# Latent attention: sums of squares of a pair of heads as rows in three column blocks of one PSUM bank, then turned; query features by one product with a table

## The chip, the cores and the metric

The kernel runs on one core of one Trainium2 chip, in one launch. The metric is the device time of that core in microseconds. Before the change it is 1613.94 us, the median of three runs (1613.84 to 1614.01).

## What is computed

Two transformer blocks on 512 tokens of width 1024, in float32. The second has a state-space branch and a latent-attention branch; the change lies in the latter. Cut to that branch, with the normalisation that the change is about:

```python
def rms_norm(x, g):
    xf = x.astype(jnp.float32)
    xf = xf * lax.rsqrt(jnp.mean(xf * xf, axis=-1, keepdims=True) + NORM_EPS)
    return (xf * g.astype(jnp.float32)).astype(x.dtype)

def mla_mixer(q_a, kv_a, k_rope_raw, q_a_norm_g, w_uq, kv_a_norm_g, w_ukv, q_norm_g, k_norm_g, cos, sin):
    q = (rms_norm(q_a, q_a_norm_g) @ w_uq).reshape(b, l, 16, 96)
    kv = (rms_norm(kv_a, kv_a_norm_g) @ w_ukv).reshape(b, l, 16, 64 + 64)
    k_nope, v = jnp.split(kv, [64], axis=-1)
    k_rope = jnp.broadcast_to(k_rope_raw[:, :, None, :], (b, l, 16, 32))
    k = jnp.concatenate([k_nope, k_rope], axis=-1)
    q, k = rms_norm(q, q_norm_g), rms_norm(k, k_norm_g)
    q = jnp.concatenate([q[..., :64], apply_rope(q[..., 64:], cos, sin)], axis=-1)
    k = jnp.concatenate([k[..., :64], apply_rope(k[..., 64:], cos, sin)], axis=-1)
    return blocked_causal_attention(q, k, v)        # softmax(q k^T / sqrt(96)), causal
```

## The kernel before, in words

The kernel is written by hand, engine by engine: each engine has one block of code whose order is the order of its queue, and engines wait for each other's semaphores. Dense products are split into a high and a low part (fp32r) and take three products each (L800 to L802). Weights come in chunks of 512 KB through a ring of four slots: SyncE loads w_raw, ScalarE makes w_hi (L1491), GpSimd makes w_lo (L660), TensorE uses them, and a slot is split again when its old chunk was used. ScalarE's splits stand at fixed places of its queue (split_weights, after).

The sixteen heads go through in eight pairs p. The loop over `heads` has eight steps i a pair, one for each block of 128 queries of each of the two heads, on every engine. In a step TensorE forms the logits of the block three ahead (head_logits, L1347), two of eight k-steps of a gate tile (column_tile of mix_gate, L800 to L802, which fills TensorE while others work), and turns the softmax of the block at hand (head_turn, L1356, which writes a bank that ScalarE copies to turned_x, L2061); every fourth step forms values (pair_values, L1368). VectorE scales the logits and takes the maximum (head_max, L2862) and divides by the sum (head_scaled, L2870, L2871); ScalarE takes the exponential (head_probs, L2053).

Beside this the next pair is prepared. Bank 1 takes the query products (project_query), bank 2 the keys of both heads (project_keys), then their sums of squares, then the spread roots:

- ScalarE squares the queries into sq_q (L2028, one buffer, which the sums must have left) and the keys into sq_k (L2032), and copies the keys to k_raw (L2038).
- VectorE makes the query features in four operations a head (query_features, L2807 to L2814): the 64 plain rows times a gain, two rotary parts, and their sum, into q_s. Even and odd heads lie in different rows of q_s, with zero rows between.
- TensorE sums the squares with the squares as the stationary side and a column of ones as the moving side (query_sums, L1319, and key_sums, L1327), four products of 128 tokens each, so that the sums stand as columns, one token to a partition.
- VectorE takes the roots from these columns (head_roots, L2823 to L2844) and widens those of the keys into r_wide; TensorE spreads them as rows into bank 2 (key_spread, L1335), and VectorE makes the keys (head_keys, L2851, L2852).

Where they stand in the loop on TensorE: project_keys and the first project_query at step 0, the second project_query and the first query_sums at step 1, key_sums and the second query_sums at step 2, key_spread at step 4 ahead of the gate's products. The first pair's stand before the loop, between products of last_out.

All mix_gate tiles use bank 0. A tile takes four steps; at steps 0 and 4 a new one is opened, and the opening waits until ScalarE has read the last:

```python
def open_bank(t):
    if t["before"]:
        e, n = t["before"]
        pe.wait_ge(freed[e], n)
```

ScalarE reads it as gm (mix_gate, L2046) at the head of its steps 0 and 4, behind head_turned and the weight split of step 3.

Of the kernel before, what the change touches and what calls it, by code (L numbers as in the profile page):

```python
# [220 lines left out]
def build(nc, a, out):  # L221
# [4 lines left out]
    with ctx:  # L226
# [199 lines left out]
        v_tok_ready = sem("v_tok_ready")  # L426
# [60 lines left out]
        sq_q = at("sq_q", 168, [P, S])  # L487
# [8 lines left out]
        in_half = at("in_half", 207.1875, [P, 2])  # L496
# [96 lines left out]
        head_sums = sem("head_sums")  # L593
        k_ready = sem("k_ready")
# [140 lines left out]
        def _(pe):  # L735
# [567 lines left out]
            def rope_sums():  # L1303

                pe.wait_ge(krope_sq, 1)
                for ti in range(NT):
                    mm = pe.matmul(bank[7][:, ti:ti + 1], sq_q[NOPE:QK, ti * P:(ti + 1) * P],
                                   ones[NOPE:QK, 0:1], start=True, stop=True)
                mm.then_inc(krope_summed, 1)

            def query_sums(h):

                p, s = divmod(h, 2)
                pe.wait_ge(head_sq, 3 * p + (3 if s else 1))
                if not s:
                    pe.wait_ge(head_sq, 3 * p + 2)
                    pe.wait_ge(act_freed, st["head_k"][p]["freed"][1])
                for ti in range(NT):
                    mm = pe.matmul(bank[2][:, s * NT + ti:s * NT + ti + 1], sq_q[:, ti * P:(ti + 1) * P],  # L1319
                                   ones[:, 0:1], start=True, stop=True)  # L1320
                mm.then_inc(head_sums, 1)

            def key_sums(p):

                pe.wait_ge(head_sq, 3 * p + 2)
                for ti in range(NT):
                    mm = pe.matmul(bank[2][:, 2 * (NT + ti):2 * (NT + ti) + 2], sq_k[:, ti * P:(ti + 1) * P],  # L1327
                                   in_half[:, :], start=True, stop=True)
                mm.then_inc(head_sums, 1)
# [73 lines left out]
            for n, (h, ti) in enumerate(heads):  # L1403
                p, i = divmod(n, 8)
                more = 2 * p + 2 < XH
                if n + 3 < len(heads):
                    head_logits(n + 3)
# [3 lines left out]
                if more and i == 4:  # L1411
                    key_spread(p + 1)
# [56 lines left out]
        def _(act):  # L1469
# [548 lines left out]
            act.activation(sq_q[NOPE:QK, :], small2[NOPE:QK, :], ACT.Square).then_inc(krope_sq, 1)  # L2018
# [4 lines left out]
            def query_squares(h):  # L2023
                p, s = divmod(h, 2)
                tile_done(st["head_q"][h])
                if h:
                    act.wait_ge(head_sums, 3 * p + (1 if s else 0))
                act.activation(sq_q[0:QK, :], bank[1][0:QK, :], ACT.Square).then_inc(head_sq, 1)  # L2028

            def key_squares(p):  # L2030
                tile_done(st["head_k"][p])
                act.activation(sq_k[:, :], bank[2][:, :], ACT.Square).then_inc(head_sq, 1)  # L2032

            def key_features(p):
# [3 lines left out]
                act.activation(k_raw[:, :], bank[2][:, :], ACT.Copy, scale=k_gain[:, 0:1]).then_inc(act_freed, 1)  # L2038

# [32 lines left out]
            query_squares(1)  # L2072
            split_weights(st["ssd_out"][7]["parts"][0][0])
# [7 lines left out]
            for n, (h, ti) in enumerate(heads):  # L2081
# [123 lines left out]
        def _(dve):  # L2205
# [592 lines left out]
            link(dve.memset(sq_q[QK:P, :], 0.0))  # L2798
# [3 lines left out]
            def query_features(h, part):  # L2802

                b, r0 = bank[1], 64 * (h % 2)
                if part == 0:
                    dve.wait_ge(head_sq, 3 * (h // 2) + (3 if h % 2 else 1))
# [382 lines left out]
```

## Time and profile before

| | |
|---|---|
| median of three runs | 1613.94 us |
| the profiled execution's own time | 1614.17 us |
| its span | 1612.4 us |
| TensorE products, busy | 1590.4 us, 99% |
| VectorE, busy | 1046.4 us, 65% |
| ScalarE, busy | 742.1 us, 46% |
| GpSimd, busy | 661.0 us, 41% |
| latent attention in the span | about 905 to 1160 us |

PE is TensorE, DVE is VectorE, ACT is ScalarE, POOL is GpSimd, SP is SyncE. The span is the time from the first to the last instruction, the profiled execution's own time lies 1.8 us above it. Ends of TensorE's products are modelled and overlap the start of the next one. A float32 product is shown as two records, an fp32r or bf16 product and a float32 transpose as one.

### The profile page before, as it was taken

How to read it: one execution, taken by the hardware profiler on the slowest of the kernel's cores; microseconds unless marked ns; L12 is line 12 of the kernel's file. 1: busy time of each engine (PE TensorE's matmuls, PEld its weight loads, DVE VectorE, ACT ScalarE, POOL GpSimd, SP SyncE). 2: the span in 40 equal slices, each digit the busy share in tenths (PEclk: the TensorE clock that was granted, in tenths of full speed). 3: DMA queues.
4: the chain of work that ended last, by engine and by line, in shares of the span. 5: the costliest groups of instructions: out<-in, count | busy, mean ns of one | idle time of the engine just before them, and what ended most of it. 6: DMA issues, size and time to landing. Idle time of an engine off the chain costs nothing.

```text
span 1612.4 us, 22129 instructions
## 1 busy us (share of the span) xinstructions
PE 1590.4 (99%) x7779; PEld 1264.7 (78%) x7779; DVE 1046.4 (65%) x1684; ACT 742.1 (46%) x1287; POOL 661.0 (41%) x307
## 2 busy tenths in 40 slices
PE   7999999999999999999999999999999999999999
PEld 6688767777888888777778877777788888888887
DVE  6699586677436877777775078878586765566100
ACT  5423465565345555555553255454534443434220
POOL 4344563333454245244464332222254354444442
PEclk9999999999999999999999999999999999999999
DMA  6243322214333135211123322121333233333331
GB/s 213 79 118 95 89 79 66 66 53 143 92 105 105 53 113 166 78 54 53 53 62 95 91 69 63 53 66 53 112 97 100 79 105 93 102 91 103 93 98 59
DMA packets 40364, 143.39 MB, mean 89 GB/s; under 512 B 4494, under 2 KB 5166, under 8 KB 39894
## 3 DMA queue, kind: packets, MB, share of 16 engines
q1 hardware_dynamic: 37600, 131.96, 27.3%
q10 hardware_dynamic: 2678, 10.27, 1.9%
q8 instruction: 56, 0.92, 0.2%
q14 instruction: 30, 0.25, 0.0%
HBM read 137.63 MB, written 4.58 MB: 88 GB/s over the span
## 4 chain that ended last, share of the span: by engine, by line
PE 84%; issue 9%; DVE 3%; POOL 3%; ACT 1%; DMA 0%; POOLq 0%; DVEq 0%; ACTq 0%
PE bank L800 18%; PE bank L802 18%; PE bank L801 18%; PE bank L1463 4%; PE bank L1462 4%; PE bank L1461 4%; POOL w_lo L660 2%; PE bank L1347 2%; PE bank L851 1%; PE bank L852 1%; PE bank L853 1%; PE bank L1368 1%; PE bank L1356 1%; PE bank L1254 1%; PE bank L1260 1%
## 5 line engine op out<-in xcount | busy, mean ns | idle before, releaser
L660 POOL TENSOR_TENSOR w_lo<-w_raw,w_hi 128x1024 fp32r<-128x1024 f32 x241 | 592.7, 2463 | 915.7 <-ACT w_hi L1491 778.4
L800 PE MATMUL bank<-u_hi,w_hi 128*128 128x512 f32 x768 | 323.6, 421 | 0.8 <-ACT gm L2046 0.8
L1491 ACT ACTIVATE w_hi<-w_raw 128x1024 fp32r<-128x1024 f32 x197 | 207.3, 1056 | 210.5 <-PE bank L802 169.2
L802 PE MATMUL bank<-u_hi,w_lo 128*128 128x512 f32 x768 | 300.6, 391 | 0.0
L801 PE MATMUL bank<-u_lo,w_hi 128*128 128x512 f32 x768 | 299.7, 390 | 0.0
L800 PEld LDWEIGHTS bank<-u_hi,w_hi 128*128 128x128 f32 x768 | 144.5, 188 | 43.1 <-issue 13.5
L802 PEld LDWEIGHTS bank<-u_hi,w_lo 128*128 128x128 f32 x768 | 144.1, 188 | 31.4
L801 PEld LDWEIGHTS bank<-u_lo,w_hi 128*128 128x128 f32 x768 | 144.7, 188 | 30.4 <-issue 2.4
L1461 PE MATMUL bank<-u_hi,w_hi 128*128 128x512 f32 x288 | 112.0, 389 | 0.0
L1462 PE MATMUL bank<-u_lo,w_hi 128*128 128x512 f32 x288 | 112.0, 389 | 0.0
L1463 PE MATMUL bank<-u_hi,w_lo 128*128 128x512 f32 x288 | 112.0, 389 | 0.0
L3047 DVE TENSOR_TENSOR h_res<-h_res,bank 128x512 f32<-128x512 f32 x8 | 5.5, 688 | 107.1 <-PE bank L802 107.1
L800 PE MATMUL bank<-act_hi,w_hi 128*128 128x512 f32 x176 | 68.5, 389 | 0.0
L801 PE MATMUL bank<-act_lo,w_hi 128*128 128x512 f32 x176 | 68.5, 389 | 0.0
L802 PE MATMUL bank<-act_hi,w_lo 128*128 128x512 f32 x176 | 68.5, 389 | 0.0
L2623 DVE SCALAR_TENSOR_TENSOR taps<-bank,vecs,taps 128x511 f32<-128x511 f32 (+2 forms) x72 | 53.8, 748 | 19.4 <-ACT taps L1898 17.6
L2061 ACT COPY turned_x<-bank 128x128 f32<-128x128 f32 (+3 forms) x64 | 27.1, 424 | 82.7 <-PE bank L1356 82.7
L1462 PEld LDWEIGHTS bank<-u_lo,w_hi 128*128 128x128 f32 x288 | 54.1, 188 | 11.3
L1461 PEld LDWEIGHTS bank<-u_hi,w_hi 128*128 128x128 f32 x288 | 54.1, 188 | 11.2
L1463 PEld LDWEIGHTS bank<-u_hi,w_lo 128*128 128x128 f32 x288 | 54.1, 188 | 11.2
L3003 DVE SCALAR_TENSOR_TENSOR ffn_g<-bank,vecs,ffn_g 128x511 f32<-128x511 f32 x22 | 16.5, 748 | 55.2 <-ACT ffn_g L2131 55.2
L800 PE MATMUL bank<-y_hi,w_hi 128*128 128x512 f32 x128 | 50.8, 397 | 0.0
(486 smaller groups left out, 3416.0 us busy)
## 6 DMA issues: line engine op xcount, KB each, us to landing
w_raw<-weights SPq DMA_DIRECT2D x243, 512.0 KB, 3.6
xt<-x_t SPq DMA_DIRECT2D x8, 256.0 KB, 6.3
hank<-bias_dram ACTq DMA_DIRECT2D x8, 256.0 KB, 4.7
xt<-x_t ACTq DMA_DIRECT2D x1, 2048.0 KB, 8.9
h_dram<-h_res ACTq DMA_DIRECT2D x1, 2048.0 KB, 7.7
h_res<-h_dram ACTq DMA_DIRECT2D x1, 2048.0 KB, 7.4
out<-h_res SPq DMA_DIRECT2D x8, 256.0 KB
p_val<-p_t ACTq DMA_DIRECT2D x1, 512.0 KB, 11.1
```

Source lines behind the costliest of these rows:

```text
L660: pool.tensor_tensor(w_lo[:, j, :], w_raw[:, j, :], w_hi[:, j, :].bitcast(F32), ALU.subtract).then_inc(w_lo_ready, 1)
L800: pe.matmul(o, hi, xh, start=(i == 0), stop=False)
L801: pe.matmul(o, hi, xl, start=False, stop=False)
L802: mm = pe.matmul(o, lo, xh, start=False, stop=(i == n - 1))
L1347: pe.matmul(bank[3 + n % 3][:, 0:W], q_s[:, h % 4, ti * P:W], k_s[:, h % 4, 0:W], start=True, stop=True).then_inc(x_logits, 1)
L1461: pe.matmul(bank[j][:, :], hi, xh, start=(k == 0), stop=False)
L1462: pe.matmul(bank[j][:, :], hi, xl, start=False, stop=False)
L1463: mm = pe.matmul(bank[j][:, :], lo, xh, start=False, stop=(k == KD - 1))
L1491: act.activation(w_hi[:, c % RING, :], w_raw[:, c % RING, :], ACT.Copy).then_inc(w_hi_ready, 1)
L2061: act.copy(turned_x[h % 2][ti][:, :], bank[6][:, 0:(ti + 1) * P]).then_inc(x_turned_out, 1)
L2623: ins = dve.scalar_tensor_tensor(acc[:, back:S], b[:, 0:S - back], w(n - 1 - back), acc[:, back:S], ALU.mult, ALU.add)
L3003: step(dve.scalar_tensor_tensor(acc[:, 1:S], b[:, 0:S - 1], up_vec("ffn_conv_w", 12 * g + (3 * j + 1)), acc[:, 1:S], ALU.mult, ALU.add), n)
```

## The change

The sums of squares of a pair are formed with the squares as the moving side: three products of 512 columns put them as rows into bank 2, 32 rows for each query (by_query, each row the same sum) and 32 for each of the two keys (by_key, 64 rows in one product). ScalarE copies the bank to sq_k (rows_copied), and four transposes bring it back as columns; VectorE reads one column of each block of 32. Squares of queries have three buffers, so that the second no longer waits for the first one's sums.

The query features are one product of the whole bank with the table trig, into which gain, cosine and sine are put beforehand; the rotary halves stay unsummed in rows 64 to 127 and the keys carry the rotary part twice, so that the logits sum them. The sum of squares therefore counts rows 64 to 127 half (by_query is 0.5 there). No rows of q_s and k_s need to be zero.

In the loop, head_rows stands at step 2, head_columns at step 3, key_spread at step 4 but behind the gate's products, and the logits of step 5 behind that step's gate products. On VectorE the roots stand behind the maximum of step 3, and both heads' keys together behind that of step 4.

```diff
-            def query_sums(h):
-
-                p, s = divmod(h, 2)
-                pe.wait_ge(head_sq, 3 * p + (3 if s else 1))
-                if not s:
-                    pe.wait_ge(head_sq, 3 * p + 2)
-                    pe.wait_ge(act_freed, st["head_k"][p]["freed"][1])
+            def head_rows(p):
+
+                pe.wait_ge(head_sq, 3 * p + 3)
+                pe.wait_ge(act_freed, st["head_k"][p]["freed"][1])
+                for s in range(2):
+                    pe.matmul(bank[2][32 * s:32 * s + 32, :], by_query[:, :], sq_q[s and (2 if p else 1)][:, :],
+                              start=True, stop=True)
+                pe.matmul(bank[2][64:P, :], by_key[:, :], sq_k[:, :], start=True, stop=True).then_inc(head_sums, 1)
+
+            def head_columns(p):
+
+                pe.wait_ge(sums_copied, p + 1)
                 for ti in range(NT):
-                    mm = pe.matmul(bank[2][:, s * NT + ti:s * NT + ti + 1], sq_q[:, ti * P:(ti + 1) * P],
-                                   ones[:, 0:1], start=True, stop=True)
-                mm.then_inc(head_sums, 1)
...
+                    mm = pe.transpose(bank[2][:, ti * P:(ti + 1) * P], sq_k[:, ti * P:(ti + 1) * P], ident[:, :])
+                mm.then_inc(sums_turned, 1)
...
-            query_sums(0)
-            column_tile(last_out, of_y, part=(9, 12))
-            key_sums(0)
-            query_sums(1)
-            column_tile(last_out, of_y, part=(12, 16))
+            column_tile(last_out, of_y, part=(9, 11))
+            head_rows(0)
+            column_tile(last_out, of_y, part=(11, 14))
+            head_columns(0)
+            column_tile(last_out, of_y, part=(14, 16))
...
-                if n + 3 < len(heads):
+                if n + 3 < len(heads) and not (more and i == 5):
                     head_logits(n + 3)
...
-                if more and i == 4:
-                    key_spread(p + 1)
                 last = n + 1 == len(heads)
                 if more:
                     column_tile(st["mix_gate"][2 * p + 1 + i // 4], of_u2, part=(i % 4 * 2, i % 4 * 2 + 2))
...
                     project_query(2 * p + 3)
-                    query_sums(2 * p + 2)
+                if more and i == 5:
+                    head_logits(n + 3)
                 if more and i == 2:
-                    key_sums(p + 1)
-                    query_sums(2 * p + 3)
+                    head_rows(p + 1)
+                if more and i == 3:
+                    head_columns(p + 1)
+                if more and i == 4:
+                    key_spread(p + 1)
                 head_turn(n)
...
-                if h:
-                    act.wait_ge(head_sums, 3 * p + (1 if s else 0))
-                act.activation(sq_q[0:QK, :], bank[1][0:QK, :], ACT.Square).then_inc(head_sq, 1)
+                if p:
+                    act.wait_ge(head_sums, p)
+                act.activation(sq_q[s and (2 if p else 1)][:, :], bank[1][:, :], ACT.Square).then_inc(head_sq, 1)
...
+            def rows_copied(p):
+
+                act.wait_ge(head_sums, p + 1)
+                act.copy(sq_k[:, :], bank[2][:, :]).then_inc(sums_copied, 1)
...
                 if more and i == 2:
                     query_squares(2 * p + 3)
+                    rows_copied(p + 1)
                 head_turned(n)
...
+            link(dve.tensor_copy(rope[96:P, :], rope[64:96, :]))
+            link(dve.memset(trig[0:64, :], 1.0))
+            link(dve.tensor_scalar(trig[:, :], trig[:, :], gain("q_g", 0, P), None, ALU.mult))
...
-                    dve.tensor_scalar(q_s[r0:r0 + 64, h % 4, :], b[0:64, :], gain("q_g", 0, 64), None, ALU.mult)
-                    link(dve.scalar_tensor_tensor(rope[96:P, :], b[96:P, :], gain("q_g", 96, P), trig[96:P, :], ALU.mult,
-                                                  ALU.mult))
...
+                free(dve.tensor_tensor(q_s[:, h % 4, :], bank[1][:, :], trig[:, :], ALU.mult))
...
-                dve.wait_ge(head_sums, 3 * p + 3)
+                dve.wait_ge(sums_turned, p + 1)
...
-                if more and i == 4:
-                    head_keys(2 * p + 2)
                 if n + 1 < len(heads):
                     head_scaled(n + 1)
+                if n + 3 < len(heads):
+                    head_max(n + 3)
                 if more and i == 3:
                     head_roots(p + 1)
-                if n + 3 < len(heads):
-                    head_max(n + 3)
...
                     if i == 4:
+                        head_keys(2 * p + 2)
                         head_keys(2 * p + 3)
```

How it moves TensorE's instructions, at two places. The first is step 2 of a pair: the last of the gate's products, then the sums, then the turning of the softmax (L1356, now L1354). Before, and then with the change:

```order
L802 MATMUL bank<-u_hi,w_lo 128x512
L1327 MATMUL bank<-in_half,sq_k 128x2 x4
L1319 MATMUL bank<-ones,sq_q 128x1 x4
L1356 MATMUL bank<-squares_f,probs_x 128x128 x2
L1347 MATMUL bank<-k_s,q_s 128x512
```

```order
L804 MATMUL bank<-u_hi,w_lo 128x512
L1318 MATMUL bank<-sq_q_200,by_query 32x512
L1318 MATMUL bank<-sq_q_202,by_query 32x512
L1320 MATMUL bank<-sq_k,by_key 64x512
L1354 MATMUL bank<-squares_f,probs_x 128x128 x2
L1345 MATMUL bank<-k_s,q_s 128x512
```

Eight small products became three of 512 columns, and the four of step 1 are gone too.

The second is the end of step 3 and step 4: the turning of step 3, the logits (L1347, now L1345), key_spread (L1335, now L1333) and the gate's products (L800 to L802, now L802 to L804), of which the first opens a new tile. Before, and then with the change:

```order
L1356 MATMUL bank<-squares_f,probs_x 128x128 x2
L1347 MATMUL bank<-k_s,q_s 128x512
L1335 MATMUL bank<-squares_f,r_wide_207 128x128 x2
L1335 MATMUL bank<-squares_f,r_wide_208 128x128 x2
L800 MATMUL bank<-u_hi,w_hi 128x512
L801 MATMUL bank<-u_lo,w_hi 128x512
```

```order
L1326 MATMUL bank<-squares_f,sq_k 128x128 x4
L1354 MATMUL bank<-squares_f,probs_x 128x128 x2
L1345 MATMUL bank<-k_s,q_s 128x512
L802 MATMUL bank<-u_hi,w_hi 128x512
L803 MATMUL bank<-u_lo,w_hi 128x512
L804 MATMUL bank<-u_hi,w_lo 128x512
L802 MATMUL bank<-u_hi,w_hi 128x512
L803 MATMUL bank<-u_lo,w_hi 128x512
L804 MATMUL bank<-u_hi,w_lo 128x512
L1333 MATMUL bank<-squares_f,r_wide_209 128x128 x2
L1333 MATMUL bank<-squares_f,r_wide_210 128x128 x2
```

key_spread went behind the six gate products, and the four transposes of the sums stand ahead of the turning.

ScalarE in steps 2 to 4, with the semaphores that each instruction waits for: the squares, the turned blocks (L2061, now L2068), the softmax, the weight split (L1491) and the gate's reading (L2046, now L2053). Before, and then with the change:

```order
L2028 ACTIVATE sq_q<-bank 96x512 [waits head_sums,dense_done]
L2061 COPY turned_x_190<-bank 128x256 [waits x_sum,x_turn]
L2053 ACTIVATE probs_x,x_cols<-probs_x,x_cols 128x384 [waits x_max]
L2061 COPY turned_x_194<-bank 128x256 [waits x_sum,x_turn]
L1491 ACTIVATE w_hi<-w_raw 128x1024 [waits dense_done,w_landed2]
L2046 ACTIVATE gm<-bank,half_b 128x512 [waits gates_used,dense_done]
```

```order
L2028 ACTIVATE sq_q_202<-bank 128x512 [waits head_sums,dense_done]
L2045 COPY sq_k<-bank 128x512 [waits head_sums]
L2068 COPY turned_x_190<-bank 128x256 [waits x_sum,x_turn]
L2060 ACTIVATE probs_x,x_cols<-probs_x,x_cols 128x384 [waits x_max]
L2068 COPY turned_x_194<-bank 128x256 [waits x_sum,x_turn]
L1491 ACTIVATE w_hi<-w_raw 128x1024 [waits dense_done,w_landed0]
L2053 ACTIVATE gm<-bank,half_b 128x512 [waits dense_done]
```

One copy came in ahead of the turned block of step 2; the split and the gate's reading stand as they did.

## Rows read from the trace of the kernel before

**Rows 1.** The page: busy time of each engine.
```profile
PE 1590.4 (99%) x7779; PEld 1264.7 (78%) x7779; DVE 1046.4 (65%) x1684; ACT 742.1 (46%) x1287; POOL 661.0 (41%) x307
```

**Rows 2.** Windows, one pair: from:to, length, busy us (instructions) by engine, clock, DMA.
```profile
1033.21:1061.22 28.01, 27.65 (x173) 22.01 (x175) 23.32 (x61) 14.30 (x35) 7.17 (x3) 1.00 0.20 57
```

**Rows 3.** Timeline of TensorE, sums of one pair: start us, us, engine, line, operation.
```profile
1038.33 0.95 PE L1319 MATMUL bank<-ones,sq_q 128*128 128x1 f32 x8
1039.14 0.31 PE L1356 MATMUL bank<-squares_f,probs_x 128*128 128x128 f32 x1
...
1041.33 0.95 PE L1327 MATMUL bank<-in_half,sq_k 128*128 128x2 f32 x8
1042.13 1.03 PE L1319 MATMUL bank<-ones,sq_q 128*128 128x1 f32 x8
1043.03 0.41 PE L1356 MATMUL bank<-squares_f,probs_x 128*128 128x128 f32 x2
```

**Rows 4.** Timeline of TensorE, steps 3 to 6 of the same pair.
```profile
1045.52 0.38 PE L1356 MATMUL bank<-squares_f,probs_x 128*128 128x128 f32 x2
1045.74 1.02 PE L1347 MATMUL bank<-k_s,q_s 128*128 128x512 f32 x2
1047.12 1.16 PE L1335 MATMUL bank<-squares_f,r_wide 128*128 128x128 f32 x8 [0.36 <-DVE r_wide L2841]
1048.04 0.47 PE L800 MATMUL bank<-u_hi,w_hi 128*128 128x512 f32 x1
...
1052.77 0.39 PE L1347 MATMUL bank<-k_s,q_s 128*128 128x128 f32 x2
```

**Rows 5.** Timeline of TensorE, step 0 of the first pair in the loop.
```profile
951.91 0.39 PE L801 MATMUL bank<-u_lo,w_hi 128*128 128x512 f32 x1
952.14 0.40 PE L802 MATMUL bank<-u_hi,w_lo 128*128 128x512 f32 x1
952.78 0.50 PE L800 MATMUL bank<-qn_hi,w_hi 128*128 128x512 f32 x1 [0.24 <-DVE q_s L2814]
```

**Rows 6.** Chain that ended last, step 3 of a pair: start us, us, what.
```profile
1043.44 0.86 PE bank L1347 x2
```

**Rows 7.** Timeline of TensorE: values of the first attention; spreads of the scan.
```profile
207.25 2.38 PE L958 MATMUL bank<-turned,att_v 128*64 128x512 f32 x16
209.55 0.50 PE L800 MATMUL bank<-u_hi,w_hi 128*128 128x512 f32 x1
...
667.75 0.39 PE L1121 MATMUL bank<-a_rows,minus_b 3*128 3x512 bf16 x2
667.97 0.38 PE L1125 MATMUL bank<-a_rows,ones_b 3*128 3x512 bf16 x2
668.28 0.40 PE L1136 MATMUL bank<-a_rows,ones_b 3*64 3x512 bf16 x2
```

**Rows 8.** Timeline of ScalarE at that place; then gm and gate, last pair.
```profile
1045.94 0.37 ACT L2061 COPY turned_x<-bank 128x256 f32<-128x256 f32 x1 [1.48 <-PE bank L1356]
1046.21 1.06 ACT L1491 ACTIVATE w_hi<-w_raw 128x1024 fp32r<-128x1024 f32 x1
1047.16 0.68 ACT L2046 ACTIVATE gm<-bank,half_b 128x512 f32<-128x512 f32 x1
...
1141.97 0.69 ACT L2046 ACTIVATE gm<-bank,half_b 128x512 f32<-128x512 f32 x1
...
1142.71 0.50 PE L800 MATMUL bank<-u_hi,w_hi 128*128 128x512 f32 x1 [0.83 <-ACT gm L2046]
```

**Rows 9.** Timeline of VectorE at that place: the roots, the first key.
```profile
1044.62 0.17 DVE L2823 TENSOR_SCALAR root_half<-bank 128x8 f32<-128x8 f32 x1
...
1046.57 0.49 DVE L2841 COPY r_wide<-r_qk 128x256 f32<-128x256 f32 x2
...
1048.32 0.68 DVE L2851 TENSOR_TENSOR k_s<-k_raw,bank 64x512 f32<-64x512 f32 x1 [0.38 <-PE bank L1335]
```

**Rows 10.** Groups of VectorE, 905 to 1165: busy us, mean ns, idle before.
```profile
L2814 DVE TENSOR_TENSOR q_s<-bank,rope 32x512 f32<-32x512 f32 x16 | 11.0, 688 | 0.6
```

More of the change, by code:

```diff
@@ L486, in build @@
         k_s = at("k_s", 64, [P, 4, S])
-        sq_q = at("sq_q", 168, [P, S])
+        sq_q = [at(f"sq_q{i}", kb, [P, S]) for i, kb in enumerate((168, 164, 132))]
         sq_k = at("sq_k", 166, [P, S])
@@ L2797, in _, with query_features @@
             link(dve.tensor_tensor(rope[64:96, :], rope[64:96, :], rope_2[64:96, :], ALU.add))
-            link(dve.memset(sq_q[QK:P, :], 0.0))
-            dve.sem_inc(latent_consts, 1)
[L2802 to L2806, printed above, removed]
-                    dve.tensor_scalar(q_s[r0:r0 + 64, h % 4, :], b[0:64, :], gain("q_g", 0, 64), None, ALU.mult)
-                    link(dve.scalar_tensor_tensor(rope[96:P, :], b[96:P, :], gain("q_g", 96, P), trig[96:P, :], ALU.mult,
-                                                  ALU.mult))
-                else:
-                    link(dve.scalar_tensor_tensor(b[64:96, :], b[64:96, :], gain("q_g", 64, 96), trig[64:96, :],
-                                                  ALU.mult, ALU.mult))
-                    r1 = 32 if h % 2 else 64
-                    free(dve.tensor_tensor(q_s[r1:r1 + 32, h % 4, :], b[64:96, :], rope[96:P, :], ALU.add))
+            link(dve.tensor_copy(rope[96:P, :], rope[64:96, :]))
+            link(dve.memset(trig[0:64, :], 1.0))
+            link(dve.tensor_scalar(trig[:, :], trig[:, :], gain("q_g", 0, P), None, ALU.mult))
+            for half in range(2):
+                r = slice(64 * half, 64 * half + 64)
+                dve.memset(by_query[r, :], 0.5 if half else 1.0)
+                dve.memset(by_key[r, 32 * half:32 * half + 32], 1.0)
+                ins = dve.memset(by_key[r, 32 - 32 * half:64 - 32 * half], 0.0)
+            link(ins)
+            dve.sem_inc(latent_consts, 1)
+            def query_features(h):
+                dve.wait_ge(head_sq, 3 * (h // 2) + (3 if h % 2 else 1))
+                free(dve.tensor_tensor(q_s[:, h % 4, :], bank[1][:, :], trig[:, :], ALU.mult))
             def head_roots(p):
@@ L2846, in head_keys @@
             def head_keys(h):
[L2848 removed]
+                r0 = 64 * (h % 2)
                 dve.wait_ge(rk_spread, h // 2 + 1)
                 dve.wait_ge(act_freed, st["head_k"][h // 2]["freed"][1])
[L2851 to L2852 removed]
+                dve.tensor_tensor(k_s[0:64, h % 4, :], k_raw[r0:r0 + 64, :], bank[2][r0:r0 + 64, :], ALU.mult)
+                dve.tensor_tensor(k_s[64:P, h % 4, :], rope[64:P, :], bank[2][r0:r0 + 64, :],
                                   ALU.mult).then_inc(k_ready, 1)
@@ L2890, in _ @@
             dve.sem_inc(latent_consts, 1)
-            for x in (q_s, k_s):
-                for h in range(4):
-                    r0 = 0 if h % 2 else QK
-                    ins = dve.memset(x[r0:r0 + 32, h, :], 0.0)
-            link(ins)
             dve.wait_ge(krope_summed, 1)
```

45 lines of the change are left out of this document (19 added, 26 removed).

## The prediction

> **What bounds the kernel now.** I read the page first: TensorE is busy for 1590.4 of 1612.4 us [rows 1]. Then the stretches, one pair of latent-attention heads at a time: of a pair's 28.01 us TensorE works 27.65, VectorE 23.32, ScalarE 14.30 and GpSimd 7.17 [rows 2]. So only what changes TensorE's own work, or its few waits, changes the time. In the timeline of such a pair the places that the change touches are the sums of squares [rows 3] and the stretch from step 3 into step 4, where TensorE waits for VectorE's roots before key_spread [rows 4].
>
> TensorE's rows have modelled ends, some 0.16 us past the point at which the next product can start: a 512-column fp32r product is shown as 0.39 to 0.40 us, and its successor starts 0.23 us after it [rows 5]. So I reckon from start to start.
>
> **The change part by part.**
>
> *Sums of squares, eight pairs.* Before, twelve small products a pair: four for the first query take 1039.14 - 1038.33 = 0.81 us, and four for the keys with four for the second query 1043.03 - 1041.33 = 1.70 us, in all 2.51 us [rows 3]. They go. In their place stand three products of 512 columns (head_rows) and four transposes (head_columns). A transpose costs 0.10 us more for each further one (0.31 us for one, 0.41 for two [rows 3]); four make 0.4. A float32 product of 512 columns takes 0.86 us of the chain, its two records together [rows 6]. Nothing in the trace has three blocks of unlike width, so I bound the three from both sides:
> - One after another: 3 x 0.86 + 0.2 = 2.78 us.
> - All at once: 0.86 + 0.2 = 1.06 us. That products into different column halves do run together the values of the first attention show: eight float32 products into alternating halves, 512, 384, 256 and 128 columns for each of two heads, take 209.55 - 207.25 = 2.30 us [rows 7]. One after another they would be 2560 columns, 4.30 us; two at a time 2.15 us, and 0.15 us is left for going in and out.
> - The value I take lies between: the two query products (32 columns wide each) together, then, after the pipe has emptied, the key product (64 wide): 0.1 + 0.86 + 0.1 + 0.86 + 0.1 = 2.0 us. The nearest rows for a change of width: two pairs of the same form start 0.22 us apart (667.75, 667.97), the next pair, 64 wide instead of 128, 0.31 us after them (668.28) [rows 7]: a change of width costs a gap, and every pair in this trace that overlaps has equal widths.
>
> So 2.0 + 0.4 = 2.4 against 2.51: -0.11 us a pair (ends: -1.05 and +0.67). The Trainium skill, page TensorE: Matmul & The Clock Gate, section Part 3: Packing small matmuls, has three 32-wide blocks of 512 columns run 2.38 times as fast as one after another; by that figure the three would take 2.58 / 2.38 = 1.08 us, an estimate from the page. No run here shows it yet; it would be the end "all at once", and is a rival below.
>
> *key_spread moves behind the mix-gate products of step 4, seven pairs.* This is the part that I expect to decide. There is one bank for all mix_gate tiles; step 4 opens a new tile and must wait until ScalarE has copied the last one out (gm). Before, key_spread stood ahead of it: TensorE starts the turning of step 3 at 1045.52, the logits at 1045.74, is through with them at 1046.60, waits 0.52 us for the roots, starts key_spread at 1047.12 and the gate at 1048.04 [rows 4]. ScalarE meanwhile takes the turned block (1045.94), splits a weight chunk (1046.21) and reads the gate tile from 1047.16 to 1047.84 [rows 8]. The gate found its bank free, with only 0.2 us to spare. In the change the gate products follow the logits at once, and ScalarE's chain is the same, since it hangs on the turning of step 3. How a gate waits for gm the last pair shows: gm 1141.97 + 0.69, gate at 1142.71, 0.05 us later [rows 8]. So the gate can start 1047.84 + 0.04 - 1045.52 = 2.36 us after the turning, TensorE is there after 1046.60 - 1045.52 = 1.08 us, and stands 1.28 us. The old 0.52 us goes: the roots take from 1044.62 to 1047.06, 2.44 us [rows 9], begin some 0.2 us after the turning of step 3 (the four transposes stand just ahead of it, and ScalarE's answer to a turning comes 0.42 us after its start [rows 4, 8]), and are done 2.64 us after it; TensorE comes to key_spread after 2.36 + 6 x 0.23 = 3.74 us. Net +0.76 us a pair.
>
> Behind key_spread, VectorE makes both heads' keys in one run, four operations of 0.69 us, and the logits of step 6 need the last. Before, they began 1.20 us after key_spread's start (1048.32 [rows 9] against 1047.12 [rows 4]); 1.20 + 4 x 0.69 = 3.96 us. TensorE got there 1052.77 - 1047.12 = 5.65 us after key_spread's start [rows 4], with the gate of step 4 in between; without its six products 4.27 us. No wait, by 0.3 us; if VectorE is late, 0.3 us a pair at most, and I put that into the range.
>
> *ScalarE.* One copy of 512 columns more a pair, about 0.6 us (sq_k), behind a wait for head_rows. The turning of step 2 and the softmax of step 3 queue behind it; TensorE's turning of step 3 comes 0.2 + 0.86 + 6 x 0.23 + 0.4 = 2.8 us after head_rows (turning, logits, gate, transposes), and three operations of at most some 0.7 us, like those of [rows 8], fit into that. Hidden, at 14.30 of 28.01 us busy [rows 2]; if that cover went, each late 0.1 us of ScalarE would lengthen the gate's wait by as much. In front of the loop the copy holds the split of one weight chunk up by some 3 us, at a place where GpSimd and TensorE do not yet need it.
>
> *VectorE.* Four operations a query, the cheapest of 0.69 us [rows 10], become one like it: at least 3 x 0.69 = 2.1 us less a head, 33 us in all. TensorE waits for none of them but once: project_query of the first loop pair starts at 952.78 instead of 952.14 + 0.23, 0.41 us [rows 5]. That goes. The rest is idle time of an engine with 4.7 us of it a pair already. The table, the rope copy and the memsets are made where VectorE stands idle before the heads. No DMA is added or moved, and neither GpSimd's nor SyncE's order changes.
>
> *Sum:* seven pairs in the loop x (-0.11 + 0.76) = +4.55; the first pair, summed outside it, -0.11; the first projection -0.41. Together +4.0 us on the profiled execution's 1614.17 us, which lies 0.23 us above the median of the runs, so **1617.9 us** by that median of 1613.94.
>
> **The rivals.** 0.2% of the time, 3.2 us, is about what a measurement of this kernel can tell from no change.
> - *All three column blocks run at once.* For it: overlapping halves, row 207.25 [rows 7]. Against it: the unlike widths, and the gap at each change of form. Then 1.46 us instead of 2.51 a pair: 7 x (-1.05 + 0.76) - 1.05 - 0.41 = -3.5, so 1610.4 us. This is the other side, and decides where the key product starts within 0.1 us of the queries' instead of 0.9 us after them. The Trainium skill's page named above gives this case.
> - *The gate does not wait.* ScalarE would have to be through with gm 1.28 us earlier than its queue had it in every pair before. Against it: the split of 1.06 us lies between the turned block and gm, in the new order as in the old [rows 8]. Then only a wait of some 0.2 us before key_spread is left of the old 0.52: 7 x (-0.11 - 0.32) - 0.52 = -3.5, also 1610.4 us.
> - *Nothing overlaps.* The three products take 2.78 us: 7 x (0.67 + 0.76) + 0.67 - 0.41 = +10.3, so 1624.2 us. Against it: 2.30 instead of 4.30 us [rows 7].
> - *The freed VectorE time pays.* If TensorE's rows hid waits for VectorE, up to 33 us would come off. Against it: 0.36 us of TensorE's 28.01 us a pair is all that it stands still, and the one wait named there is for the roots [rows 2, 4].
>
> **How the numbers follow.** The forecast (queries together, keys after them, gate waits) gets 0.55; all at once 0.24; the gate not waiting 0.08; nothing overlapping 0.08; others 0.05. The forecast's own range is 1616 to 1620.5: 0.2 us a pair either way in the gate's wait or the gaps, and late keys at the upper end. The range for eight times in ten must take in the case of all at once and reaches from 1609.5 to 1621.0. Slower by over 0.2% is the forecast less its lower edge, and nothing overlapping: 0.57. The two cases at 1610.4 lie on the border of 0.2%, so I halve them: faster 0.20, and with the forecast's lower edge 0.23 for no change.
>
> **What would show it.** In the changed profile: head_rows' second query product starting with the first, the key product about 0.9 us later, the turning behind them some 2.0 us after the first; a wait of TensorE's gate line for gm, seven times, about 1.1 us each as modelled ends show it (0.16 less than by starts); none for r_wide; a pair of about 28.7 us instead of 28.01; VectorE some 4 us less busy a pair. The forecast is wrong if that gate wait is missing, or if the three products start together.

## The result, and the profile after

The changed kernel takes **1626.16 us** (median of six runs, 1625.97 to 1626.30), the kernel before in the same session 1613.97 us (six runs, 1613.65 to 1615.48). The ratio is 1.0074, with a 95% interval from 1.0064 to 1.0084: slower by 12.2 us, where 1617.9 was forecast and 1621.0 was the upper end of the range. Now and then a run of most of these kernels comes out 1.5 to 1.9 us longer, at a mean clock of 0.999 instead of 1.000; a median can fall on either side of that, and e9's falls on the longer side.

The page's first line of the changed kernel, which answers to [rows 1]:

```profile
PE 1591.4 (98%) x7667; PEld 1248.5 (77%) x7667; DVE 1014.7 (62%) x1632; ACT 745.6 (46%) x1295; POOL 660.6 (41%) x307
```

TensorE works as long as before, within 1 us, VectorE 31.7 us less, and the span is 12.1 us longer (1624.5 against 1612.4). So nothing was added to the work; TensorE stands still more. The view of waits names where, over the stretch of the heads (line, what it waited for, us in total, times, longest):

```profile
PE bank L802 <- ACT gm L2053: 8.8, 8, 1.1
PE bank L1333 <- DVE r_wide L2852: 5.5, 7, 0.8
```

The first is the gate that was forecast: seven waits of 1.1 us, and the one of the last pair that was there before. The second was forecast to vanish, and has doubled (0.36 us a time in [rows 4], 0.77 now). A pair now takes 29.84 us (step-0 logits at 1039.78 and 1069.62) against 28.01 [rows 2]: seven times +1.83 is +12.8 of the span, and what lies outside the loop gives 0.7 back.

The timeline of TensorE in the changed kernel, steps 2 to 4 of that pair (L1318 and L1320 are head_rows, L1326 head_columns, L1333 key_spread, L1345 logits, L1354 a turning, L802 the gate):

```profile
1043.28 0.27 PE L1354 MATMUL bank<-squares_f,probs_x 128*128 128x128 f32 x1
...
1045.53 1.05 PE L1318 MATMUL bank<-sq_q,by_query 128*32 128x512 f32 x4
1046.51 1.07 PE L1320 MATMUL bank<-sq_k,by_key 128*64 128x512 f32 x2
1047.51 0.44 PE L1354 MATMUL bank<-squares_f,probs_x 128*128 128x128 f32 x2
...
1050.04 0.60 PE L1326 MATMUL bank<-squares_f,sq_k 128*128 128x128 f32 x4
1050.47 0.38 PE L1354 MATMUL bank<-squares_f,probs_x 128*128 128x128 f32 x2
1050.69 1.02 PE L1345 MATMUL bank<-k_s,q_s 128*128 128x512 f32 x2
1052.85 0.50 PE L802 MATMUL bank<-u_hi,w_hi 128*128 128x512 f32 x1 [1.14 <-ACT gm L2053]
...
1054.13 0.39 PE L804 MATMUL bank<-u_hi,w_lo 128*128 128x512 f32 x1
...
1055.29 1.16 PE L1333 MATMUL bank<-squares_f,r_wide 128*128 128x128 f32 x8 [0.77 <-DVE r_wide L2852]
1056.29 0.49 PE L1354 MATMUL bank<-squares_f,probs_x 128*128 128x128 f32 x3
```

Read from start to start. Rows and columns take 1.98 + 0.43 us. The logits are through at 1050.69 + 0.86 = 1051.55, the gate starts at 1052.85: 1.30 us of standing. The gate is through at 1054.13 + 0.23 = 1054.36, key_spread starts at 1055.29: 0.93 us of standing. From the turning of step 3 to that of step 4 it is 5.82 us; before it was 1049.50 - 1045.52 = 3.98 (the turning of step 3 in [rows 4], and that of step 4 behind it). All of the +1.83 us lies there: up to the turning of step 3, what step 1 saves (0.82) steps 2 and 3 spend (0.34 and 0.47).

Why are the roots late? First the timelines of the other three engines there:

```profile
1051.16 1.06 ACT L1491 ACTIVATE w_hi<-w_raw 128x1024 fp32r<-128x1024 f32 x1
1052.12 0.68 ACT L2053 ACTIVATE gm<-bank,half_b 128x512 f32<-128x512 f32 x1
...
1050.67 0.17 DVE L2831 TENSOR_SCALAR root_half<-bank 128x8 f32<-128x8 f32 x1 [0.95 <-PE bank L1326]
...
1052.20 0.18 DVE L2846 TENSOR_TENSOR root_t<-root_t,root_half 128x16 f32<-128x16 f32 x1
1052.41 2.29 DVE L2847 SCALAR_TENSOR_TENSOR r_qk<-root_t,r_qk 128x16 f32<-128x16 f32 x1
1054.74 0.49 DVE L2852 COPY r_wide<-r_qk 128x256 f32<-128x256 f32 x2
...
1052.29 2.38 POOL L662 TENSOR_TENSOR w_lo<-w_raw,w_hi 128x1024 fp32r<-128x1024 f32 x1 [10.05 <-ACT w_hi L1491]
```

Ten small operations make the roots, nine of them in 0.16 to 0.18 us. The last, L2847, takes 2.29 us on the same 16 columns. GpSimd's subtraction for a weight chunk began 0.12 us ahead of it and ends at 1054.67, and L2847 ends 0.03 us later. Its group, over all eight pairs (busy us, mean ns), beside that of the operation of the same form in the round before:

```profile
L2847 DVE SCALAR_TENSOR_TENSOR r_qk<-root_t,r_qk 128x16 f32<-128x16 f32 x8 | 16.3, 2034 | 0.3
L2843 DVE SCALAR_TENSOR_TENSOR r_qk<-root_t,r_qk 128x16 f32<-128x16 f32 x8 | 1.4, 175 | 0.3
```

Seven of the eight are stretched; that of the first pair, outside the loop, is not. The trace of the kernel before has the same thing in another place, and a near miss here (VectorE and GpSimd, timelines):

```profile
1035.46 0.16 DVE L2870 RECIPROCAL x_cols<-x_cols 128x1 f32<-128x1 f32 x1
1035.66 1.76 DVE L2871 TENSOR_SCALAR probs_x<-probs_x,x_cols 128x256 f32<-128x256 f32 x1
...
1038.79 0.35 DVE L2871 TENSOR_SCALAR probs_x<-probs_x,x_cols 128x256 f32<-128x256 f32 x1
...
1046.36 0.17 DVE L2836 SCALAR_TENSOR_TENSOR r_qk<-root_t,r_qk 128x16 f32<-128x16 f32 x1
...
1034.88 2.39 POOL L660 TENSOR_TENSOR w_lo<-w_raw,w_hi 128x1024 fp32r<-128x1024 f32 x1 [8.98 <-ACT w_hi L1491]
1047.34 2.39 POOL L660 TENSOR_TENSOR w_lo<-w_raw,w_hi 128x1024 fp32r<-128x1024 f32 x1 [10.07 <-ACT w_hi L1491]
```

The softmax scaling of 256 columns takes 0.35 us alone and 1.76 beside GpSimd, until 0.15 us after GpSimd's end. The roots were through at 1047.06, 0.28 us before GpSimd began. Set against the turning of step 3, GpSimd starts at +1.82 us before and after, as its subtraction follows the split, and the split the copy of that turned block. The roots run from -0.90 to +1.54 before, and start at +0.20 after, behind the transposes. Unhindered they would end at about +2.6, and GpSimd is in the way from +1.82.

The theory: an operation of VectorE with its operands in SBUF that comes up while GpSimd subtracts waits for GpSimd's end. Not every such operation does: the RECIPROCAL of one column, SBUF to SBUF, takes its 0.16 us in the midst of GpSimd's subtraction (1035.46). The Trainium skill, page SBUF — State Buffer, section Who interferes with whom, has a rule that tells the two apart: a pair of ports shared by VectorE and GpSimd is an exclusive lock, a VectorE instruction with two SBUF inputs contends with a GpSimd instruction that reads SBUF, one in a mode that takes both ports contends with GpSimd too, and one with at most one SBUF input outside these modes does not. Who comes second for the pair, it says, blocks fully rather than slows. The trace agrees so far, with 2.29 us for 0.17 at two SBUF inputs, and 0.16 us for the RECIPROCAL with its one. The rival: the roots are slow by themselves, by reading their sums with a stride or by coming straight after the transposes.

### The profile page after: what moved, and what is told of

Same layout as the page of the kernel before. It is cut to its first block, busy times and chain, and to the rows that moved or that the text cites. A ratio compares the mean times of both kernels' runs of the same rounds, so it can differ in the third digit from the quotient of the medians.

```text
span 1624.5 us, 21873 instructions
## 1 busy us (share of the span) xinstructions
PE 1591.4 (98%) x7667; PEld 1248.5 (77%) x7667; DVE 1014.7 (62%) x1632; ACT 745.6 (46%) x1295; POOL 660.6 (41%) x307
## 4 chain that ended last, share of the span: by engine, by line
PE 83%; issue 9%; DVE 4%; POOL 3%; ACT 1%; DMA 0%; POOLq 0%; SPq 0%; DVEq 0%; ACTq 0%
PE bank L802 18%; PE bank L804 17%; PE bank L803 17%; PE bank L1462 4%; PE bank L1461 4%; PE bank L1463 4%; POOL w_lo L662 2%; PE bank L1345 2%; PE bank L853 1%; PE bank L854 1%; PE bank L855 1%; PE bank L1366 1%; PE bank L1354 1%; PE bank L1256 1%; DVE r_qk L2847 1%
## 5 line engine op out<-in xcount | busy, mean ns | idle before, releaser
L802 PE MATMUL bank<-u_hi,w_hi 128*128 128x512 f32 x768 | 324.0, 422 | 8.8 <-ACT gm L2053 8.8
L1491 ACT ACTIVATE w_hi<-w_raw 128x1024 fp32r<-128x1024 f32 x197 | 207.4, 1056 | 210.6 <-PE bank L804 169.4
L804 PE MATMUL bank<-u_hi,w_lo 128*128 128x512 f32 x768 | 300.5, 391 | 0.0
L802 PEld LDWEIGHTS bank<-u_hi,w_hi 128*128 128x128 f32 x768 | 144.4, 188 | 58.3 <-ACT gm L2053 15.0
L804 PEld LDWEIGHTS bank<-u_hi,w_lo 128*128 128x128 f32 x768 | 144.1, 188 | 31.5
L802 PE MATMUL bank<-act_hi,w_hi 128*128 128x512 f32 x176 | 68.5, 389 | 0.0
L804 PE MATMUL bank<-act_hi,w_lo 128*128 128x512 f32 x176 | 68.5, 389 | 0.0
L2873 DVE CUSTOM_DVE_ANT_0 probs_x<-bank,mask_x,r_qk 128x128 f32<-128x128 f32 (+3 forms) x64 | 35.0, 549 | 53.0 <-PE bank L1345 52.7
L1462 PEld LDWEIGHTS bank<-u_lo,w_hi 128*128 128x128 f32 x288 | 54.1, 188 | 11.1
L2068 ACT COPY turned_x<-bank 128x128 f32<-128x128 f32 (+3 forms) x64 | 27.3, 426 | 74.6 <-PE bank L1354 74.6
```

Source lines behind the costliest of these rows:

```text
L802: pe.matmul(o, hi, xh, start=(i == 0), stop=False)
L804: mm = pe.matmul(o, lo, xh, start=False, stop=(i == n - 1))
L1462: pe.matmul(bank[j][:, :], hi, xl, start=False, stop=False)
L1491: act.activation(w_hi[:, c % RING, :], w_raw[:, c % RING, :], ACT.Copy).then_inc(w_hi_ready, 1)
L2068: act.copy(turned_x[h % 2][ti][:, :], bank[6][:, 0:(ti + 1) * P]).then_inc(x_turned_out, 1)
L2873: dve.tensor_tensor_reduce(out=probs_x[:, n % 4, 0:W], in0=bank[3 + n % 3][:, 0:W], in1=mask_x[:, S - W:S], scale=r_qk[:, h // 2 % 2, q:q ...
```

## The experiments

Times are medians, ratios are to the kernel before in the same session (1613.94 to 1614.05 us). Diffs are against the changed kernel.

**e1: GpSimd out of the way, by leaving its work out.**

```diff
-                low_part(c, c % RING)
+                if c in cut:
+                    pool.wait_ge(w_hi_ready, c + 1)
+                    pool.tensor_tensor(w_lo[:, c % RING, 0:8], w_raw[:, c % RING, 0:8],
+                                       w_hi[:, c % RING, 0:8].bitcast(F32), ALU.subtract).then_inc(w_lo_ready, 1)
+                else:
+                    low_part(c, c % RING)
```

> GpSimd's low part of the weight chunk that ScalarE splits in step 3 is formed for 8 of its 1024 columns only (the rest of that low part is left out, once in each of the seven pairs); nothing else changes. Theory (the last root operation waits for GpSimd's subtraction): that operation falls from 2.3 us to about 0.17, key_spread's wait of 0.93 us goes, the gate's wait for gm of 1.30 us stays: 7 x -0.93 = -6.5, so about 1619.6 us, ratio to the kernel before 1.0035. Rival (the roots are slow by themselves, by their chain or their strided sums): the last root operation stays at 2.3 us and the time at about 1626.

Measured: 1618.77 us, ratio 1.0029 (1.0018 to 1.0040), 7.4 us less than the change. The last root operation and GpSimd's short one in its trace:

```profile
1050.89 0.18 DVE L2856 SCALAR_TENSOR_TENSOR r_qk<-root_t,r_qk 128x16 f32<-128x16 f32 x1
...
1050.79 0.20 POOL L739 TENSOR_TENSOR w_lo<-w_raw,w_hi 128x8 fp32r<-128x8 f32 x1 [10.02 <-ACT w_hi L1500]
```

The operation is back at 0.18 us, the wait for r_wide is gone from the list, that for gm stands unchanged (8.8 us). The rival falls. A pair gives back 7.4 / 7 = 1.06 us, 0.93 of standing and about 0.1 for the second restart (key_spread takes 1.00 us to the turning behind it in the changed kernel, 0.89 here).

**e2: the split moved to where ScalarE idles.** All of the work is done.

```diff
                     query_squares(2 * p + 3)
+                    after(st["head_q"][2 * p + 3])
                     rows_copied(p + 1)
...
-                if more and i == 3:
-                    after(st["head_q"][2 * p + 3])
```

> ScalarE splits the weight chunk of step 3 in step 2 instead, between the second query's squares and the copy of the rows, where it stands idle for 2.67 us. Theory (the split makes the gate late on ScalarE, and GpSimd's subtraction behind it makes the roots late on VectorE): gate wait 1.30 to about 0.33 us, key_spread's wait 0.93 to 0, 7 x -1.9 = -13.3, so about 1612.9 us. Rival (the roots are late by themselves): only the gate's wait shrinks, 7 x -0.97 = -6.8, and what is left behind key_spread may take part of that back: 1619.4 us or more.

Measured: 1612.18 us, ratio 0.9991 (0.9981 to 1.0001). That is 14.0 us less than the change, and not to be told from the kernel before. One order on ScalarE made both losses: the split lay ahead of gm, and GpSimd's subtraction follows the split. TensorE's logits and the gate's first product in its timeline:

```profile
1044.53 1.02 PE L1345 MATMUL bank<-k_s,q_s 128*128 128x512 f32 x2
1045.75 0.50 PE L802 MATMUL bank<-u_hi,w_hi 128*128 128x512 f32 x1 [0.19 <-ACT gm L2053]
```

The gate stands 1045.75 - (1044.53 + 0.86) = 0.36 us, and r_wide is gone from the list of waits.

**e3: four column blocks of one width.**

```diff
-                pe.matmul(bank[2][64:P, :], by_key[:, :], sq_k[:, :], start=True, stop=True).then_inc(head_sums, 1)
+                for s in range(2):
+                    mm = pe.matmul(bank[2][64 + 32 * s:96 + 32 * s, :], by_key[:, 32 * s:32 * s + 32], sq_k[:, :],
+                                   start=True, stop=True)
+                mm.then_inc(head_sums, 1)
```

> The key product of 64 columns is issued as two products of 32 columns, one for each head, so that all four column blocks have one width. Theory (the change of width lets the pipe empty): the four products start together and the turning of step 2 comes about 1.05 us after the first instead of 1.98; seven pairs x -0.93, and as much in the first pair at most: -6.5 to -7.4, so about 1619 us. Rival (products of unlike operands do not overlap, whatever the width): two more products one after the other or in a second pair, turning after 1.98 us as now, or 2.9: 1626 to 1633 us.

Measured: 1618.22 us, ratio 1.0025 (1.0015 to 1.0035), 7.9 us less than the change. TensorE's timeline (each product has two records):

```profile
1041.13 0.62 PE L1318 MATMUL bank<-sq_q,by_query 128*32 128x512 f32 x2
1041.14 0.62 PE L1321 MATMUL bank<-sq_k,by_key 128*32 128x512 f32 x2
1041.58 0.60 PE L1318 MATMUL bank<-sq_q,by_query 128*32 128x512 f32 x2
1041.59 0.60 PE L1321 MATMUL bank<-sq_k,by_key 128*32 128x512 f32 x2
1042.12 0.44 PE L1357 MATMUL bank<-squares_f,probs_x 128*128 128x128 f32 x2
```

All four start within 0.01 us, and the turning comes after 0.99 us instead of 1.98. One after another they would take 4 x 0.86 = 3.44. So it was the change of width that made the key product wait. The Trainium skill says so on its page TensorEngine Tiling (Array Packing), section Key Properties: another tiling mode, not merely another tile, empties the engine first. Both traces agree with it, 0.98 us between the widths and 0.01 without a change.

**e4: key_spread ahead of the gate, as before.**

```diff
+                if more and i == 4:
+                    key_spread(p + 1)
                 last = n + 1 == len(heads)
...
-                if more and i == 4:
-                    key_spread(p + 1)
                 head_turn(n)
```

> key_spread stands ahead of the gate products of step 4 again, as in the kernel before; all else is the change. Theory (roots late by GpSimd): key_spread still starts 4.82 us after the turning of step 3, the gate's six products follow it instead of hiding part of that wait, and the turning of step 4 comes 7.2 us after that of step 3 instead of 5.82: 7 x +1.4 = +9.7, so about 1636 us. Rival (the wait for gm is what counts, the roots are done 2.6 us after the turning, as forecast): key_spread waits 1.6 us, the gate not at all, step 4 shrinks by about 0.7 us: about 1621 us.

Measured: 1649.04 us, ratio 1.0221 (1.0204 to 1.0238), 22.9 us more than the change. The direction is the theory's, the size is not. key_spread does start 1062.27 - 1057.49 = 4.78 us after the turning, but then, in most pairs, runs slowly. Its row of the timeline in the pair at 1062:

```profile
1062.27 2.07 PE L1333 MATMUL bank<-squares_f,r_wide 128*128 128x128 f32 x8 [3.53 <-DVE r_wide L2852]
```

The same row two pairs earlier, which does not run slowly:

```profile
998.34 1.16 PE L1333 MATMUL bank<-squares_f,r_wide 128*128 128x128 f32 x8 [3.54 <-DVE r_wide L2852]
```

The windows behind the logits of the pair at 1062 (from:to, length, busy us of TensorE first, the granted clock third from the end):

```profile
1059.50:1062.20 2.70, 0.00 (x0) 0.00 (x0) 2.67 (x4) 1.02 (x3) 2.16 (x1) 0.87 0.00 0
1062.20:1064.00 1.80, 1.73 (x9) 1.73 (x9) 1.35 (x6) 0.00 (x0) 0.00 (x0) 0.50 0.64 105
1064.00:1066.70 2.70, 2.70 (x8) 2.02 (x8) 2.26 (x4) 0.00 (x0) 0.00 (x0) 0.50 0.31 124
1066.70:1068.60 1.90, 1.90 (x16) 1.46 (x14) 1.13 (x3) 1.02 (x2) 0.00 (x0) 0.58 0.00 0
1068.60:1070.00 1.40, 1.40 (x10) 1.11 (x7) 0.00 (x0) 1.12 (x3) 0.91 (x1) 1.00 0.00 0
```

TensorE stood still for 3.5 us, and came back at half the clock, 0.50 or 1.2 GHz. key_spread and the gate take 1066.70 - 1062.27 = 4.43 us, where e10 below, with the same order at the full clock, takes 2.39. The pairs differ: all seven stand 3.5 us, in three the clock falls while TensorE still stands, in three within 1.3 us of its starting again, and in the one at 998.34 it stays at 1.00. Over the seven, key_spread and the gate take 25.8 us instead of 7 x 2.38 = 16.7, most of the 11 us by which the profiled execution (1647.18) exceeds the expectation. This is the term that the expectation lacked.

**e10: the same order without GpSimd in the way** (the edits of e2 and e4 together).

> key_spread ahead of the gate products of step 4, as in the kernel before, and the split of step 3 moved to step 2, so that GpSimd is out of the way: what the new place of key_spread is worth by itself. The roots are done 2.65 us after the turning of step 3, TensorE is through with the logits after 1.08, key_spread starts at about 2.7, the gate after it without a wait, the turning of step 4 comes 2.7 + 0.9 + 1.4 = 5.0 us after that of step 3, against 3.81 with key_spread behind the gate: 1612.18 + 7 x 1.2 = 1620.6 us if the move helps as the rows say. Rival (the move itself costs, as the forecast of +0.76 us a pair had it): below 1612.

Measured: 1620.94 us, ratio 1.0045 (1.0028 to 1.0062), 0.3 us from the number expected, and the clock stays at 1.00. From its timeline of TensorE:

```profile
1048.24 1.02 PE L1345 MATMUL bank<-k_s,q_s 128*128 128x512 f32 x2
1050.73 1.16 PE L1333 MATMUL bank<-squares_f,r_wide 128*128 128x128 f32 x8 [1.46 <-DVE r_wide L2851]
```

Against e2, key_spread behind the gate is worth 8.8 us. Against the kernel before, which has the same order, e10 is 6.9 us slower, 1.0 us a pair: TensorE stands 1050.73 - (1048.24 + 0.86) = 1.63 us before key_spread instead of 0.52, as the sums, turned only in step 3, bring the roots 1.1 us later. That is the price of the turned rows, and the new place of key_spread pays it.

**e8: the split behind gm.** The diff is that of e2, with the added line behind mix_gate(2 * p + 1) at step 4 instead.

> The change, with ScalarE's split of step 3 put behind gm in step 4 instead of ahead of it. The gate's wait shrinks from 1.30 to about 0.3 us. GpSimd's subtraction then starts some 2.4 us after the turning of step 3, when the roots are through, and meets the copies into r_wide, the scaling of the query roots and the softmax scaling behind them. Theory (any VectorE operation with both operands in SBUF that comes up beside the subtraction waits for its end): one of these takes some 2 us longer, VectorE's keys come about 2 us late, and TensorE waits for them or for r_wide: about 1626 us, with the last root operation at 0.17 us. Rival (only that last root operation suffers): about 1613 us.

Measured: 1625.68 us, ratio 1.0073 (1.0058 to 1.0089). From its timelines of VectorE and GpSimd:

```profile
1052.57 2.34 DVE L2854 TENSOR_SCALAR r_qk<-r_qk 128x8 f32<-128x8 f32 x1
...
1052.42 2.46 POOL L662 TENSOR_TENSOR w_lo<-w_raw,w_hi 128x1024 fp32r<-128x1024 f32 x1 [10.60 <-ACT w_hi L1491]
```

Its view of waits, over the heads:

```profile
PE bank L1345 <- DVE k_s L2862: 10.3, 14, 0.9
PE bank L802 <- ACT gm L2053: 2.2, 8, 0.8
```

The last root operation is at 0.17 us, and the next one, eight columns, takes 2.34 instead of 0.16. The keys come late, and TensorE loses 10.3 us at the logits that need them, in 14 waits; with some 0.1 us for each restart that is about what the shorter gate wait and the vanished wait for r_wide gave (8.8 - 2.2 + 5.5 = 12.1). The loss moved with GpSimd's start from one operation to another.

**e9: the last roots worked in PSUM.** GpSimd's work stays where and as it is.

```diff
-                link(dve.tensor_tensor(root_t[:, :], root_t[:, :], root_half[:, :], ALU.mult))
-                link(dve.scalar_tensor_tensor(r, root_t[:, :], 2.0 / 3.0, r, ALU.subtract, ALU.mult))
+                link(dve.tensor_tensor(bank[2][:, 0:16], root_t[:, :], root_half[:, :], ALU.mult))
+                link(dve.scalar_tensor_tensor(bank[2][:, 16:32], bank[2][:, 0:16], 2.0 / 3.0, r, ALU.subtract, ALU.mult))
+                link(dve.tensor_scalar(r[:, q], bank[2][:, 16:24], -ROOT_SCALE, None, ALU.mult))
...
-                    keys = r[:, 2 * NT + 4 * i:2 * NT + 4 * i + 4]
+                    keys = bank[2][:, 24 + 4 * i:28 + 4 * i]
...
-                link(dve.tensor_scalar(r[:, q], r[:, q], -ROOT_SCALE, None, ALU.mult))
```

> The change, with the last step of the roots worked in bank 2 (PSUM), which is free there: its product, the roots themselves, the scaling of the query roots and both copies into r_wide each take an operand from the bank. ScalarE's split, GpSimd's subtraction and their times stay. Theory (only operations whose operands all lie in SBUF wait for the subtraction): the last root operation takes about 0.2 us beside it, key_spread's wait of 0.93 us goes, the gate's 1.30 us stays; the softmax scaling behind takes the 2 us instead, which by the trace of the first experiment just reaches the keys: 1619 to 1621 us. Rival (any VectorE operation waits while GpSimd works): 1626 us.

Measured: 1620.31 us (seven runs, 1618.43 to 1620.49), ratio 1.0034 (1.0023 to 1.0046). Its timelines of VectorE and GpSimd:

```profile
1049.16 0.18 DVE L2847 SCALAR_TENSOR_TENSOR bank<-bank,r_qk 128x16 f32<-128x16 f32 x1
1049.38 0.17 DVE L2848 TENSOR_SCALAR r_qk<-bank 128x8 f32<-128x8 f32 x1
1049.58 0.76 DVE L2853 COPY r_wide<-bank 128x256 f32<-128x256 f32 x2
...
1050.43 1.20 DVE L2882 TENSOR_SCALAR probs_x<-probs_x,x_cols 128x384 f32<-128x384 f32 x1
...
1049.03 2.38 POOL L662 TENSOR_TENSOR w_lo<-w_raw,w_hi 128x1024 fp32r<-128x1024 f32 x1 [10.02 <-ACT w_hi L1491]
```

GpSimd starts at 1049.03, as early beside the roots as in the changed kernel, and four operations with an input in PSUM run through beside it (0.18, 0.17, and two copies in 0.76 us). The first large one with SBUF operands alone, the softmax scaling, is held until about GpSimd's end (1.20 us for 0.42; it ends 0.22 us after GpSimd). The wait for r_wide is gone from TensorE's list.

**e7: VectorE's time given back.** query_features issues its product four times over.

> The change, with each query feature product issued four times over, so that VectorE is given back 3 x 0.69 us a head, 33 us in all. Theory (VectorE's removed time lay beside TensorE's work): 1626 to 1627 us; at most the 0.4 us wait of the first projection comes back. Rival (the freed time paid, and hid a larger loss elsewhere): up to +33 us, 1659.

Measured: 1626.52 us, ratio 1.0075 (1.0060 to 1.0090): VectorE is busy 44.6 us longer (1059.3 against 1014.7), 33.2 of it the repeated products and 10.2 softmax scaling that waits for GpSimd again, and the time changes by 0.4.

**e5 and e6: the edits that help, together.** e5 is e2 with e3. e6 adds this on ScalarE:

```diff
-                if more and i == 4:
-                    mix_gate(2 * p + 1)
...
+                if more and i == 3:
+                    mix_gate(2 * p + 1)
                 head_turned(n)
```

> Both edits that helped by themselves: the split of step 3 moved to step 2 (1612.18 us alone) and the key product as two products of 32 columns (1618.22 alone, 7.94 less than the change). Theory (the two losses lie in different stretches and add up): 1612.18 - 7.94 = 1604.2 us, ratio to the kernel before 0.994. Rival (shortening step 2 brings the roots or ScalarE into a new wait): between 1606 and 1612 us.

Measured: 1603.97 us, ratio 0.9938 (0.9924 to 0.9952). The two add up, to 0.2 us.

> The same two edits, and ScalarE's gm of step 4 ahead of the copy of step 3's turned block, where ScalarE stands idle for 1.8 us: the gate tile is full when the transposes of the rows start. Theory: the gate's remaining wait, about 0.2 us of pure standing and 0.1 of restarting, goes: 7 x -0.24 = -1.7 on the kernel with both edits, about 1602.5 us. Rival (the turned copy, now 0.7 us later, makes the turning of step 4 or the softmax late): no gain, 1604 us or more.

Measured: 1603.22 us, ratio 0.9933 (0.9919 to 0.9947), 0.8 us under e5 where 1.7 was expected, and not to be told from e5 by these intervals. The gate's wait is gone from the list, apart from the last pair's, but the roots, which end as late as ever, now set key_spread (TensorE's timeline, then VectorE's):

```profile
1042.31 0.40 PE L802 MATMUL bank<-u_hi,w_hi 128*128 128x512 f32 x1
...
1043.23 1.16 PE L1336 MATMUL bank<-squares_f,r_wide 128*128 128x128 f32 x8
...
1042.69 0.49 DVE L2854 COPY r_wide<-r_qk 128x256 f32<-128x256 f32 x2
```

key_spread starts 0.05 us after the roots' copies are through (1043.18), and 0.23 us after the gate's last product is (1042.31 + 3 x 0.23 = 1043.00).

## Why the prediction was wrong

- **The step that failed** is the one on key_spread: "the roots take from 1044.62 to 1047.06, 2.44 us [...] and are done 2.64 us after" the turning, so that TensorE, arriving after 3.74 us, would not wait. The start was right (+0.20 us). But 2.44 us held only because GpSimd's subtraction began 0.28 us after the roots were through, and in the new order it begins ahead of the last operation. They were done at 1054.74 + 0.49 = 1055.23, 4.76 us after the turning, and TensorE stood 0.93 us, with its restart 1.06 us a pair (e1: 7.4 us in all). The change was costed as if GpSimd's order, since it was not touched, could not matter; its time against the moved step was never looked at. e1 (its work cut), e8 (its start moved) and e9 (the operands moved) each show GpSimd as the cause.
- **The gate's wait** was right: 1.28 us forecast, 1.30 measured. That "the gate does not wait" fell with it. Its cause, the split ahead of gm, is shown by e2, where the wait shrinks to 0.36 us, and by e8, where the split stands behind gm and the list's 8.8 us for gm become 2.2.
- **The sums** were right by their parts, 2.0 + 0.4 forecast, 1.98 + 0.43 measured, with the key product 0.98 us behind the queries'. With what lies between, the pair gained 0.01 us instead of 0.11. "All three column blocks run at once" fell for these widths; with equal ones (e3) it happens. Four 32-wide blocks run 3.44 / 0.99 = 3.5 times as fast as one after another. The Trainium skill, page TensorE: Matmul & The Clock Gate, section Part 3: Packing small matmuls, has three 32-wide blocks run 2.38 times as fast; no run here has three alone. For 32, 32 and 64 the trace decides: 1.98 us, where the prediction's estimate from that figure was 1.08.
- **VectorE's freed time** was worth nothing, as forecast (e7). That VectorE came out some 4 us a pair less busy (31.7 us in all), as forecast too, is in part chance: over the heads the features take 36.1 us less (47.2 before, 11.1 now), the roots' stretched last operation takes 14.9 more, and the softmax scaling of 256 columns, which met GpSimd in seven pairs before and hardly does now, 8.0 less.
- **The first projection** no longer waits: 952.30 - 952.06 = 0.24 us, against 0.64 [rows 5], the 0.41 forecast.
- **The sum**: +4.0 forecast. With 7 x 1.06 for the roots it is +11.4; the remaining 0.8 us are some 0.1 us a pair between the pieces of step 2 and 3, less what was gained outside the loop, and are not traced further. That the time came out near the rival "nothing overlaps" (1624.2) is chance: its mechanism is not there.

## What to carry to other kernels

When a step is moved, set its new time not only against the engines it waits for, but against every operation that runs beside it on an engine that shares something with its own; an operation whose own duration varies between 0.35 and 1.76 us in the trace is the sign to look for, even where it costs nothing yet. When a wait grows, look at the order of the engine that is waited for before moving the waiter: one weight split moved into an idle gap gave 14 us here. And give column blocks that are to run side by side one width.

## What the runs showed of the hardware

- An operation of 8 or 16 columns on VectorE takes 0.16 to 0.18 us alone, and 2.3 if it comes up just behind the start of GpSimd's subtraction of 1024 columns (2.38 to 2.46 us), whether it has two SBUF operands (L2847) or one with constants (e8's L2854). With an input in PSUM it takes 0.17 to 0.18 beside it (e9). A RECIPROCAL of one SBUF column takes its 0.16 us beside it as well (before).
- Four float32 products of 512 columns into four 32-wide blocks take 0.99 us together; two of them and one 64 wide take 1.98.
- In e4 TensorE stands 3.5 us in each of seven pairs; in six of them its granted clock falls to half during the wait or within 1.3 us of its end, and stays there for 3 to 7 us, and in one it stays full. After standing 1.6 us (e10) it stays full in all seven.
